# Splitting the experts' first products into three one-pass products, with their one-hot keys on ScalarE

## The diff under test

The tile of `u` and the tokens are each split into a high part, the value copied into float32r, and a low part, the rest; `up` makes three products of them in float32r per block of 128 in place of one in float32. ScalarE makes the high part of `u`, VectorE the low part. The one-hot rows of every second opening group, and of all later groups, are made on ScalarE as relu(1 - (iota - key)^2). GpSimd weights one group ahead. The ring of gathered rows moves into `xT` and the first-product tokens' tile `hT`; `xT` is stored in device memory first and loaded back at the end. The loads of `u` run further ahead of those of `v`.

```diff
+        u_high, u_low = sb([P, 2, D], F32R), sb([P, 2, D], F32R)
+        h_high, h_low = sb([P, KT, DENSE], F32R), sb([P, KT, DENSE], F32R)
...
+    def on_act(n):
+        return n >= GROUPS or n % 2 == 1
...
+            def load_u(s):
+                if s >= HELD:
+                    sp.wait_ge(u_low_made, s - HELD + 1)
+                sp.dma_start(u_in[:, s % HELD, :], ut[s]).then_inc(u_landed[s % HELD], 16)
+
+            sp.dma_start(x_d, xT[:, :, :].rearrange("p k s -> p (k s)")).then_inc(x_stored, 16)
+            for s in range(HELD):
+                load_u(s)
             for s in range(NKEY):
-                if s >= HELD:
-                    sp.wait_ge(a_made, s - HELD + 1)
-                sp.dma_start(u_in[:, s % HELD, :], ut[s]).then_inc(u_landed[s % HELD], 16)
                 if s >= HELD:
                     sp.wait_ge(y_made, s - HELD + 1)
                 sp.dma_start(v_in[:, s % HELD, :], v[s * P:(s + 1) * P, :]).then_inc(v_landed[s % HELD], 16)
+                if s + HELD < NKEY:
+                    load_u(s + HELD)
...
+            weighed(0)
             for step in range(-GROUPS, NKEY):
-                if step + GROUPS < QUARTERS * GROUPS:
-                    weighed(step + GROUPS)
+                if step + GROUPS + 1 < QUARTERS * GROUPS:
+                    weighed(step + GROUPS + 1)
...
-                pe.wait_ge(u_landed[s % HELD], 16 * (s // HELD + 1))
-                for k in range(KT):
-                    mm = nc.tensor.matmul(a_ps[:, s % 2, 0:DENSE], u_in[:, s % HELD, k * P:(k + 1) * P], hT[:, k, tok0:S],
-                                          start=(k == 0), stop=(k == KT - 1))
-                mm.then_inc(a_made, 1)
+                pe.wait_ge(u_low_made, s + 1)
+                split_products(nc, a_ps[:, s % 2, 0:DENSE], KT, lambda k: u_high[:, s % 2, k * P:(k + 1) * P],
+                               lambda k: u_low[:, s % 2, k * P:(k + 1) * P], lambda k: h_high[:, k, :],
+                               lambda k: h_low[:, k, :]).then_inc(a_made, 1)
...
+            def split_u(s):
+                act.wait_ge(u_landed[s % HELD], 16 * (s // HELD + 1))
+                nc.scalar.activation(u_high[:, s % 2, :], u_in[:, s % HELD, :], ACT.Copy).then_inc(u_high_made, 1)
+
+            def one_hot(n):
+                if n >= 2:
+                    act.wait_ge(gates_made, n - 1)
+                for j in range(GROUP):
+                    at = n % GROUPS * GROUP + j
+                    nc.scalar.activation(hot[:, n % 2, j, :], C.iota[:, :], ACT.Square, bias=picked[:, 1, at:at + 1],
+                                         scale=-1.0).then_inc(squared, 1)
+                act.wait_ge(squared, GROUP * (squares(n) + 1))
+                nc.scalar.activation(hot[:, n % 2, :, :], hot[:, n % 2, :, :].bitcast(F32), ACT.Relu, bias=C.ones[:, 0:1],
+                                     scale=-1.0).then_inc(one_made, 1)
...
             for s in range(NKEY):
+                if s + GROUPS < QUARTERS * GROUPS and on_act(s + GROUPS):
+                    one_hot(s + GROUPS)
                 act.wait_ge(a_made, s + 1)
...
+                if s + 2 < NKEY:
+                    split_u(s + 2)
...
+            def split_u(s):
+                dve.wait_ge(u_high_made, s + 1)
+                if s >= 2:
+                    dve.wait_ge(a_made, s - 1)
+                nc.vector.tensor_tensor(u_low[:, s % 2, :], u_in[:, s % HELD, :], u_high[:, s % 2, :].bitcast(F32),
+                                        ALU.subtract).then_inc(u_low_made, 1)
```

More of the change, by code:

```diff
@@ L1987, with peer_experts @@
 GROUP = 8
-def peer_experts(nc, C, hT, h_tok, stream, ids, weights, ut, u, v, u_in, y):
+def peer_experts(nc, C, xT, hT, h_tok, stream, ids, weights, ut, u, v, u_in, y, x_d):
     DENSE = (ST - GT) * P
@@ L2003, in peer_experts @@
     tok0 = GT * P
+    h_dense = hT[:, :, tok0:S]
+    rows = [(xT, hT)[r // 4][:, r % 4 * 2:r % 4 * 2 + 2, :].rearrange("p k s -> p (k s)") for r in range(RING)]
     def dealt(step):
@@ L2009, in dealt, with squares @@
         return EARLY + (ROWS - EARLY) * (step + 1) // NKEY
+    def on_act(n):
+        return n >= GROUPS or n % 2 == 1
+    def squares(n):
+        return sum(map(on_act, range(n)))
     def row(n):
@@ L2017, in peer_experts @@
         sb = lambda shape, dt=F32: ctx.enter_context(sbuf(nc, shape, dt))
-        rows, odd = sb([P, RING, D]), sb([P, D])
+        odd = sb([P, D])
+        u_high, u_low = sb([P, 2, D], F32R), sb([P, 2, D], F32R)
+        h_high, h_low = sb([P, KT, DENSE], F32R), sb([P, KT, DENSE], F32R)
         v_in = sb([P, HELD, D])
@@ L2032, in peer_experts @@
         v_landed = [sem.one(f"v_landed{r}") for r in range(HELD)]
-        turned, copied, high_made, low_made, hot_made, equal_made, parts_made, gates_begun, gates_made, gates_taken, a_made, gelu_done, w_made, y_made = [sem.one(x) for x in (
-            "picks_turned", "picks_copied", "high_made", "low_made", "hot_made", "equal_made", "parts_made", "gates_begun", "gates_made", "gates_taken", "a_made", "gelu_done", "w_made", "y_made")]
+        turned, copied, high_made, low_made, one_made, equal_made, parts_made, gates_begun, gates_made, gates_taken, a_made, gelu_done, w_made, y_made = [sem.one(x) for x in (
+            "picks_turned", "picks_copied", "high_made", "low_made", "one_made", "equal_made", "parts_made", "gates_begun", "gates_made", "gates_taken", "a_made", "gelu_done", "w_made", "y_made")]
+        x_stored, x_back, u_high_made, u_low_made, h_high_made, h_low_made, squared = [sem.one(x) for x in (
+            "x_stored", "x_back", "u_high_made", "u_low_made", "h_high_made", "h_low_made", "squared")]
+        own_made = sem.one("own_made")
         dots_gelu, dots_weighed, summed, y_taken = [sem.one(x) for x in ("dots_gelu", "dots_weighed", "summed", "y_taken")]
@@ L2050, in _ @@
                 sp.dma_start(v_in[:, s % HELD, :], v[s * P:(s + 1) * P, :]).then_inc(v_landed[s % HELD], 16)
+                if s + HELD < NKEY:
+                    load_u(s + HELD)
+            sp.wait_ge(x_stored, 16)
+            for n in range(ROWS - RING, ROWS - RING // 2):
+                wait_row(sp, n)
+            sp.dma_start(xT[:, :, :].rearrange("p k s -> p (k s)"), x_d).then_inc(x_back, 16)
+            sp.wait_ge(x_back, 16)
         @block.gpsimd
@@ L2074, in fetch_rows @@
                         wait_row(pool, n - RING)
-                    pool.indirect_dma_start(rows[:, n % RING, :], None, (u, v)[f],
+                    elif n < RING // 2:
+                        pool.wait_ge(x_stored, 16)
+                    else:
+                        pool.wait_ge(h_low_made, 1)
+                    pool.indirect_dma_start(rows[n % RING], None, (u, v)[f],
                                             bass.IndirectOffsetOnAxis(ap=stream[:, t, j:j + 1], axis=0)
@@ L2096, in gates @@
             def gates(n):
-                pe.wait_ge(hot_made, n + 1)
+                if on_act(n):
+                    pe.wait_ge(one_made, squares(n) + 1)
+                else:
+                    pe.wait_ge(own_made, n - squares(n) + 1)
                 pe.wait_ge(parts_made, n + 1)
@@ L2108, in up @@
                     pe.wait_ge(copied, 2)
+                    pe.wait_ge(h_low_made, 1)
                 else:
                     pe.wait_ge(gelu_done, s - 1)
-                pe.wait_ge(u_landed[s % HELD], 16 * (s // HELD + 1))
-                for k in range(KT):
-                    mm = nc.tensor.matmul(a_ps[:, s % 2, 0:DENSE], u_in[:, s % HELD, k * P:(k + 1) * P], hT[:, k, tok0:S],
-                                          start=(k == 0), stop=(k == KT - 1))
-                mm.then_inc(a_made, 1)
+                pe.wait_ge(u_low_made, s + 1)
+                split_products(nc, a_ps[:, s % 2, 0:DENSE], KT, lambda k: u_high[:, s % 2, k * P:(k + 1) * P],
+                               lambda k: u_low[:, s % 2, k * P:(k + 1) * P], lambda k: h_high[:, k, :],
+                               lambda k: h_low[:, k, :]).then_inc(a_made, 1)
             def down(s):
@@ L2143, in _ @@
             nc.scalar.activation(halved[:, :, 0], picked[:, 2, :], ACT.Copy).then_inc(high_made, 1)
+            nc.scalar.activation(h_high[:, :, :], h_dense, ACT.Copy).then_inc(h_high_made, 1)
+            def split_u(s):
[11 more added lines that the diff above has]
+                                     scale=-1.0).then_inc(one_made, 1)
             def take(n):
@@ L2160, in gelu_dots @@
                         nc.scalar.activation(dots_g[:, t, :], dots[:, t, :], ACT.Gelu).then_inc(dots_gelu, 1)
+            one_hot(1)
             for n in range(GROUPS):
+                if n in (8, 16):
+                    split_u(n // 8 - 1)
                 take(n)
                 gelu_dots(n - GROUPS)
+                if n + 2 < GROUPS and on_act(n):
+                    one_hot(n + 2)
             for s in range(NKEY):
+                if s + GROUPS < QUARTERS * GROUPS and on_act(s + GROUPS):
+                    one_hot(s + GROUPS)
```

(19 more changed lines are left out.)

## The computation

```python
ue = jnp.take(u, ids, axis=0)
ve = jnp.take(v, ids, axis=0)
a = jax.nn.gelu(jnp.einsum('cd,chkd->chk', xc, ue), approximate=False)
return jnp.einsum('chk,chkd->cd', (g * a).astype(xc.dtype), ve)
```

## Baseline

| | before |
|---|---|
| time, median of 3 runs | 3827.49 us (3822.95 to 3830.51) |
| the profiled execution: time, span | 3820.54 us, 3818.7 us |
| busy TensorE / its weight loads | 3250.4 us (85%) / 2353.1 us (62%) |
| busy VectorE / ScalarE / GpSimd | 2243.2 us (59%) / 890.2 us (23%) / 996.6 us (26%) |
| moved by the DMA engines | 618.01 MB |

### Profiler output for the unedited kernel

The page is one execution under the profiler, slowest core; times in us unless marked ns, Lnnn a source line. Parts: engine busy times, 40 slices in busy tenths (PEclk is TensorE's granted clock), DMA queues, the critical chain, the costliest instruction groups (busy, mean ns, idle before and its releaser), DMA issues. The chain is left out here.

```text
span 3818.7 us, 39393 instructions
## 1 busy us (share of the span) xinstructions
PE 3250.4 (85%) x14052; PEld 2353.1 (62%) x14052; DVE 2243.2 (59%) x3986; ACT 890.2 (23%) x1354; POOL 996.6 (26%) x757
## 2 busy tenths in 40 slices
PE   6779889997968979999498897653599999999997
PEld 4645668875834658878286645443466666666664
DVE  3136433365315643356463434898988999888766
ACT  2133333312214333321324333210100000000001
POOL 0020100000002100000001200003788788888653
PEclk9868999998976989999698878875599999999999
DMA  3320022352330013243134101103499999999996
GB/s 125 132 82 1 28 72 94 108 190 100 136 108 20 1 55 99 94 150 142 63 128 119 31 4 67 51 27 109 141 338 368 373 375 375 367 369 372 401 409 251
DMA packets 206528, 618.01 MB, mean 162 GB/s; under 512 B 31472, under 2 KB 65040, under 8 KB 200720
## 3 DMA queue, kind: packets, MB, share of 16 engines
q1 hardware_dynamic: 132624, 347.28, 25.9%
q0 software_dynamic: 73728, 268.47, 18.9%
HBM read 596.92 MB, written 18.74 MB: 161 GB/s over the span
## 5 line engine op out<-in xcount | busy, mean ns | idle before, releaser
L110 PE MATMUL psum<-sbuf 128*128 128x512 f32 (+1 forms) x1680 | 674.5, 401 | 196.2 <-DVE sbuf L1884 98.9
L111 PE MATMUL psum<-sbuf 128*128 128x512 f32 (+1 forms) x1680 | 660.9, 393 | 0.0
L112 PE MATMUL psum<-sbuf 128*128 128x512 f32 (+1 forms) x1680 | 660.0, 393 | 0.0
L110 PEld LDWEIGHTS psum<-sbuf 128*128 128x128 f32 x1680 | 323.1, 192 | 273.8 <-DVE sbuf L1884 100.8
L2122 PE MATMUL psum<-sbuf 128*128 128x512 f32 x1024 | 469.4, 601 | 5.8 <-DVE sbuf L2259 5.8
L1206 POOL TENSOR_TENSOR sbuf<-sbuf 64x768 fp32r<-64x768 f32 (+2 forms) x22 | 29.2, 1329 | 1689.4 <-ACT sbuf L1152 1689.4
L2113 PE MATMUL psum<-sbuf 128*128 128x256 f32 x2048 | 465.8, 381 | 0.0
L2113 PEld LDWEIGHTS psum<-sbuf 128*128 128x128 f32 x2048 | 391.0, 191 | 107.3 <-issue 60.3
L2075 POOL DMA_INDIRECT sbuf<-peer_u,sbuf x256 | 383.7, 1499 | 96.5 <-issue 55.6
L2075 POOL DMA_INDIRECT sbuf<-peer_v,sbuf x256 | 328.3, 1282 | 154.6 <-DVE sbuf L2229 102.4
L111 PEld LDWEIGHTS psum<-sbuf 128*128 128x128 f32 x1680 | 323.2, 192 | 70.1 <-issue 5.0
(11 more groups left out here) (272 smaller groups left out, 4515.4 us busy)
## 6 DMA issues: line engine op xcount, KB each, us to landing
sbuf<-peer_ut SPq DMA_DIRECT2D x128, 512.0 KB, 8.9
sbuf<-peer_v SPq DMA_DIRECT2D x128, 512.0 KB, 6.7
sbuf<-w_ffn SPq DMA_DIRECT2D x88, 512.0 KB, 3.4
sbuf<-w_mod SPq DMA_DIRECT2D x24, 1024.0 KB, 5.0
sbuf<-w_down SPq DMA_DIRECT2D x16, 1408.0 KB, 6.1
sbuf<-w_fm SPq DMA_DIRECT2D x38, 512.0 KB, 4.4
sbuf<-w_out SPq DMA_DIRECT2D x24, 512.0 KB, 3.5
sbuf<-w_tm SPq DMA_DIRECT2D x10, 1024.0 KB, 5.8
```

Source lines behind the costliest of these rows:

```text
L110: nc.tensor.matmul(acc, w_high(k), x_high(k), start=(k == 0), stop=False)
L111: nc.tensor.matmul(acc, w_high(k), x_low(k), start=False, stop=False)
L112: mm = nc.tensor.matmul(acc, w_low(k), x_high(k), start=False, stop=(k == kt - 1))
```

## On the chip

The kernel now needs 0.74% less time.

| | before | after |
|---|---|---|
| time, median | 3825.22 us (4 runs) | 3796.36 us (4 runs) |
| ratio to before | | 0.9926, 95% interval 0.9911 to 0.9941 |
| profiled execution, span | 3818.7 us | 3794.1 us |
| busy TensorE | 3250.4 us | 3198.4 us |
| busy VectorE / ScalarE / GpSimd | 2243.2 / 890.2 / 996.6 us | 2298.9 / 1396.1 / 1009.7 us |

A forecast was written before the change was run, and what follows sets the result against it. The prediction took TensorE to bound the kernel where the change acts; 50 us from 96 steps plus 13 us from the opening groups made 63 us, giving 3764 us, 8 in 10 between 3730 and 3800.

The forecast's parts named there:

- 0.5 us in each of 96 steps: Main loop, steps with gate products: each falls from 7.78 to about 7.25 us, 50 us in all.
- 7.2 us for VectorE: Main-loop step: VectorE's 93% of 7.78 us, 7.2 us, stays, so TensorE's fall to about 7.0 us is not fully expected.
- 7.1 us for the transfers: Main-loop step: transfers stay; at the most seen, 409 GB/s against 375, they would allow 7.1 us.
- VectorE's 7.2 us stays: Main-loop step: VectorE loses a 1.22 us key comparison and gains a subtraction of the same shape, so 7.2 us stays.
- The spacing of the new products: First products: 256 columns fewer save about 0.109 us, taken as the new spacing; 24 take about 2.6 us, not 3.4.
- The feared way to be slower: New weight loads do not hide, each pair takes 0.17 us: 0.65 us more per step, about 3897 us; slower: chance 0.08.
- The last 32 steps: End of the main loop: no gate products, already moving 409 GB/s; they gain nothing.
- The opening groups: Before the main loop: 16 of VectorE's 32 comparisons go to ScalarE, some 20 us, less about 7 for first splits: 13 us.

## Looking back

### Why the prediction missed

The direction and the mechanism of the products were right; the size was not: 28.9 us instead of 63, and 3796.36 us where 3764 was forecast.

**Main cause.** TensorE's own step was shortened by 0.58 us: in undisturbed steps it took 7.78 us before, from one start of the first products to the next, and 7.20 us after, from one start of the gate products to the next. But in the 60 of 96 steps that use rows of `u` the pace is set by GpSimd, and on average those kept their length: 8.17 us before and 8.02 after over 22 of them, 8.21 and 8.25 us over 34 later ones. GpSimd issues about 3.8 gathers in such a step and then weights the picks for the gate products. After the change it had no slack left: over the 22 steps its 153.32 us of work and the gaps between its instructions, 23.1 us and none over 0.31 us, fill the 176.40 us, and over the 34 steps 242.33 and 35.0 us fill all but 3 of 280.60 us. Before, it was busy for 226.61 of 279.05 us in those 34 steps and waited 20.1 us for VectorE. TensorE waited 25 times for more than 0.2 us for the gate products, 24.0 us in all, each time until 0.10 us after a weighting. Two more waits, of 5.5 and 6.2 us, ended with the one-hot keys of ScalarE, which had first waited for the last rows of `u` of a tile of tokens; with that wait of ScalarE put behind the keys the kernel took 3786.0 us beside 3788.86, no clear difference.

With GpSimd's weighting cut to one token in eight, the u-row steps fell to 7.50 and 7.67 us, and the kernel took 0.9838 of the time before instead of 0.9926 to 0.9934. With 15% fewer bytes to move, as only 128 of 1024 columns of every second tile of `u` and `v` were loaded, they stayed at 8.08 and 8.18 us. So the forecast gain of those steps went into waits for GpSimd, not into transfers.

**The failing step: "0.5 us in each of 96 steps".** The forecast was that every step with gate products falls to about 7.25 us. On average this came close in the 34 v-row steps, 8.06 to 7.46 us, and failed in the u-row steps, of which 22 of 56 took 7.25 us or less and 10 more than 8.5 us. The prediction took TensorE for the bound of the whole loop from one step of 7.78 us and from a window of 200 us in the v-row part; GpSimd, busy for 162.04 us of that window, is no term of its sum. That step was one of the shorter ones; the means of the stretches were 8.1 to 8.2 us. The difference of 0.3 to 0.4 us was for a large part time lost to waits already (15 of them, of over 0.6 us each, also ended 0.10 us after a weighting), and the window's figure of a TensorE 98% busy hid it, since the busy figure counts the whole duration of pipelined products.

**Two other bounds, 7.2 us for VectorE and 7.1 us for the transfers.** Both multiply a figure of that window, VectorE's busy share of 93% and the ratio of 375 to 409 GB/s, by 7.78 us, but the steps of the window took 8.06 us. With 8.06 us the same rows give 7.5 us for VectorE and 8.06 x 375/409 = 7.4 us for the transfers (estimates), so the forecast step of 7.25 us lay below both. No stretch of these runs moved more than 409 GB/s. When GpSimd's weighting or VectorE's work was cut, the earlier 22 u-row steps came down to 7.5 us and moved 408 GB/s, so the transfers are probably the next bound there; no run relieved GpSimd and the transfers at once.

**"VectorE's 7.2 us stays".** The forecast was that VectorE swaps a comparison for a subtraction of the same 1.22 us and keeps its time per step. In v-row steps its time fell, from 256.97 / 34 = 7.6 us to 249.47 / 34 = 7.3 us; in u-row steps it rose, from 229.41 / 34 = 6.7 us to 252.95 / 34 = 7.4 us. The comparison that left had been the one that met GpSimd's weighting (72 of 94 in these steps overlapped one); now the row operations meet it. Groups of instructions (name, form, count, busy us, mean ns), first of the kernel before, then of the kernel after:

```profile
L2229 DVE SCALAR_TENSOR_TENSOR sbuf<-sbuf 128x1024 f32<-128x1024 f32 x252 | 313.1, 1281 | 55.8 <-DMA sbuf<-peer_v,sbuf 54.9
L2222 DVE CUSTOM_DVE_ANT_0 sbuf<-sbuf 128x1024 f32<-128x1024 f32 x256 | 326.8, 1322 | 6.6 <-DMA sbuf<-peer_u,sbuf 6.6
```

```profile
L2288 DVE CUSTOM_DVE_ANT_0 sbuf<-sbuf 128x1024 f32<-128x1024 f32 x256 | 376.8, 1498 | 35.7 <-DMA sbuf<-peer_u,sbuf 34.1
L2295 DVE SCALAR_TENSOR_TENSOR sbuf<-sbuf 128x1024 f32<-128x1024 f32 x252 | 339.6, 1385 | 32.3 <-DMA sbuf<-peer_v,sbuf 32.0
```

The row operations took 76.5 us more in all (376.8 + 339.6 against 326.8 + 313.1). The Trainium skill's page "SBUF — State Buffer", section "SBUF: two separate sides", says that VectorE and GpSimd share one pair of ports as an exclusive lock, which a VectorE operation with two SBUF inputs and a GpSimd operation that reads SBUF hold against each other for a whole instruction. The trace agrees for the dot products and the weighting: of the 224 dot products in the 96 steps after, the 137 that overlap no weighting have a median of 1.21 us and none takes over 1.29 us; of the 87 that overlap one 40 take over 1.9 us. Before, only 13 of 224 overlapped one.

**What the clock added.** Before, TensorE's idle stretches over 0.6 us added up to 19.5 us in the 128 steps and the clock never fell in them. After, they added up to 45.6 us and the granted clock stood at the lower of its two levels, 1.2 of 2.4 GHz, for 54.6 us. At that level the second products start 0.853 us apart instead of 0.429, so this cost at most half of it, 27 us (an estimate). Of the 74 us that 0.58 us in each of 127 steps would have brought, 26 us more of idle time and up to 27 us of clock leave 21 us or more; from the first Gelu of the 128 steps to the last the kernel gained 23.7 us.

**The spacing of the new products.** The prediction took 0.109 us, the difference of the shortest duration (0.280 us) and the median (0.389 us) of two forms; measured 0.12 us. 24 of them take 2.9 us, not 2.6, and TensorE's step came to 7.2 us, not 7.0. The trace of the kernel before already held the figure: another stage of it runs 120 such products of 256 columns, each with a new weight tile, 0.12 us apart at the full clock:

```profile
2010.25 0.28 PE L110 MATMUL psum<-sbuf 128*128 128x256 f32 x1
2010.37 0.28 PE L111 MATMUL psum<-sbuf 128*128 128x256 f32 x1
2010.49 0.28 PE L112 MATMUL psum<-sbuf 128*128 128x256 f32 x1
```

The Trainium skill's page "TensorE: Matmul & The Clock Gate", section "Back-to-back issue gap", says that the spacing in a stream of weight loads and products is set by both, not by the columns alone. The trace is in keeping with that: the gate products, with 64 columns instead of 256, still start 0.112 us apart. No run here changed the loads alone. The feared way to be slower, weight loads that do not hide and 0.17 us for each product (a price for which no row was given), did not occur.

**What held.** The last 32 steps gained nothing, as forecast, and because of the transfers: with every second tile cut to 128 columns they fell from 7.1 to 6.3 us.

**The opening groups.** 13 us were forecast, 3.4 us came up to the first Gelu. From the moment when ScalarE takes the first group's gates to that Gelu it was 122.9 us instead of 130.5, with VectorE busy for 108.4 us instead of 120.4; but that moment came 4.2 us later. What else held the groups back was not tested. The end grew by 2.6 us, and copying `xT` back is the only work that the change added there; its share was not measured by itself.

### What to carry to other kernels

Before a faster engine is priced, count the work of every engine that feeds it for each kind of step, with the gaps between instructions; a mean over the loop, or one step of the timeline, hides the kind that is bound elsewhere. When work is moved between VectorE and GpSimd or off them, ask which remaining operation will now meet the other engine's instruction: the collision moves, it does not go. And a TensorE made faster than its suppliers idles longer at a stretch, which here cost twice, once as idle time and once as a lower clock. A share or a rate read from a window goes with the mean step of that window, not with the shortest step seen. And before a spacing is inferred from durations, look for the same form elsewhere in the trace.

### What the runs showed of the hardware

- An indirect gather of 128 rows occupies GpSimd for longer when VectorE is busy. Of the 256 gathers of rows of `u` after, the 219 that started while a VectorE operation of over 1 us was running took 1.62 us on average; the other 37 took 0.96 us, none over 1.17 us. For the rows of `v` it was 1.25 us (216) and 0.95 us (40). With VectorE's subtraction cut short, the mean of all gathers in the later 34 u-row steps fell from 1.52 to 1.34 us with GpSimd's code unchanged.
- The weighting of one token instead of eight still took 0.77 us on average in those steps, against 1.28 us, though the shortest took 0.45 us.
- With only 64 of 128 partitions of the tiles of `u` and `v` loaded, the queue of the loads moved 285.94 MB in 24.7% of the engines' span, against 351.47 MB in 27.0%, and the unchanged 268.47 MB of the gathers took 22.2% instead of 18.6%.
- The first float32r product after float32 ones starts about 0.5 us before the second (2856.03 and 2856.55 us in an undisturbed step), against 0.12 us later on; a part of that is the last second product still running.
